# A decoder block on one core: output weights placed in the expert ring, index weights projected with the index keys, and two parts of the embedding product placed in the first expert turn

**Profile.** How to read it: one execution, slowest core, us unless ns; L and a number is a source line. 1 busy time by engine, 2 the same in 40 slices (tenths; PEclk the granted TensorE clock), 3 DMA queues, 4 the chain that set the end, 5 groups by cost and what they waited for, 6 DMA issues and landing times.

```text
span 1190.8 us, 13923 instructions
## 1 busy us (share of the span) xinstructions
PE 1129.0 (95%) x5541; PEld 490.5 (41%) x5541; DVE 267.1 (22%) x545; ACT 175.8 (15%) x283; POOL 50.8 (4%) x56
## 2 busy tenths in 40 slices
PE   8999999999999999999999999999999999999976
PEld 8999844333333333333333333333333333333335
DVE  3755113111111121111111111111111111111155
ACT  4446203000000000100000000000000000000045
POOL 0160020000000000000000000000000000000021
PEclk8999999999999999999999999999999999999989
DMA  8554875998999999999999999999999999999960
GB/s 263 167 175 171 349 265 204 398 419 309 418 418 417 417 418 417 418 418 418 418 418 418 418 418 418 418 418 418 418 418 417 418 418 418 418 418 418 418 254 36
DMA packets 94141, 437.89 MB, mean 368 GB/s; under 512 B 7940, under 2 KB 23816, under 8 KB 61320
## 3 DMA queue, kind: packets, MB, share of 16 engines
q1 hardware_dynamic: 93176, 434.19, 90.7%
q0 software_dynamic: 944, 3.41, 0.8%
HBM read 436.52 MB, written 1.05 MB: 367 GB/s over the span
## 4 chain that ended last, share of the span: by engine, by line
PE 50%; DMA 25%; SPq 18%; ACT 2%; DVE 2%; issue 2%; DVEq 0%; ACTq 0%
DMA ring<-in_exp_w 21%; PE bank L1255 14%; PE bank L1289 11%; SPq L285 10%; SPq L287 8%; PE bank L997 7%; PE bank L1226 3%; PE bank L1197 3%; DMA stream<-in_ple_gate_w 2%; PE bank L1151 2%; PE bank L1247 2%; PE bank L1204 1%; PE bank L1127 1%; PE bank L1116 1%; ACT work L605 1%
## 5 line engine op out<-in xcount | busy, mean ns | idle before, releaser
L1255 PE MATMUL bank<-ring,work 128*64 128x512 f32 x1408 | 319.6, 597 | 31.3 <-DMA ring<-in_exp_w 31.3
L1289 PE MATMUL bank<-ring,work 128*64 128x512 f32 x1024 | 227.8, 597 | 7.8 <-ACT work L605 7.8
L1255 PEld LDWEIGHTS bank<-ring,work 128*64 128x64 f32 x1408 | 95.5, 136 | 251.9 <-issue 158.7
L601 ACT ACTIVATE work<-work 128x512 f32<-128x512 f32 x32 | 20.2, 630 | 785.4 <-DVE work L883 785.4
L1289 PEld LDWEIGHTS bank<-ring,work 128*64 128x64 f32 x1024 | 70.9, 137 | 144.2 <-issue 128.8
L1255 PE MATMUL bank<-stream,work 128*64 128x512 f32 x512 | 112.6, 592 | 0.0
L892 DVE COPY work<-bank 128x512 f32<-128x512 f32 x32 | 22.1, 692 | 299.2 <-PE bank L1289 299.2
L880 DVE COPY work<-ident 128x64 f32 (+1 forms) x32 | 6.3, 195 | 360.7 <-PE bank L1255 360.7
L997 PE MATMUL bank<-parts 128*128 128x256 f32 x672 | 83.9, 289 | 0.0
L997 PEld LDWEIGHTS bank<-parts 128*128 128x128 f32 x672 | 83.4, 197 | 0.7 <-issue 0.7
L1255 PEld LDWEIGHTS bank<-stream,work 128*64 128x64 f32 x512 | 36.9, 137 | 73.0 <-issue 73.0
(11 more groups left out here) (203 smaller groups left out, 717.0 us busy)
## 6 DMA issues: line engine op xcount, KB each, us to landing
ring<-in_exp_w SPq DMA_DIRECT2D x304, 1024.0 KB, 22.4
stream<-in_exp_w SPq DMA_DIRECT2D x64, 1024.0 KB, 19.7
work<-in_exp_w SPq DMA_DIRECT2D x16, 1024.0 KB, 22.8
stream<-in_w_in SPq DMA_DIRECT2D x15, 1024.0 KB, 8.0
stream<-in_w_out SPq DMA_DIRECT2D x2, 2048.0 KB, 8.5
stream<-in_ple_gate_w SPq DMA_DIRECT2D x2, 2048.0 KB, 23.6
stream<-in_w_branch_pool SPq DMA_DIRECT2D x1, 2048.0 KB, 8.6
stream<-in_w_branch_attn SPq DMA_DIRECT2D x1, 2048.0 KB, 7.7
```

The costliest lines, as they stand in the source:

```text
L1255: last = mm(ps[q * SLOT:(q + 1) * SLOT, :], xgT[:, k % 4, k // 4, :], rows[:, n * HALF:(n + 1) * HALF], start=False, stop=(k == KD - 1), s ...
L1289: last = mm(y_ps[q * SLOT:(q + 1) * SLOT, :], actT[:, k % 4, k // 4, :], w2u[:, k % 2, q * HALF:(q + 1) * HALF], start=(k == 0), stop=(k = ...
```

**Timings so far.**

| what | value |
|---|---|
| time, median of 3 | 1193.64 us (1191.98 to 1194.21) |
| the profiled execution's span | 1190.8 us |
| TensorE busy | 1129.0 us (95%) |
| loads by the hardware queue | 434.19 MB, 90.7% of the DMA engines' span |
| chain of waits: TensorE, DMA, load queue | 50%, 25%, 18% |
| W1 product of one turn (first at 204.29 us) | 13.73 us |
| start of one turn to the next, third turn on | 27.97 us |
| ScalarE copy of one bank, 128x512 | 0.56 us mean |

**Computes.**

```python
# SEQ 256, D_MODEL 1024, 32 experts, top 4; all float32
h = _rmsnorm(x, norm1_g[i])
proj = h @ w_in[i]
u, q, k, v, qi, ki, wi, gates = jnp.split(proj, IN_SPLITS, axis=-1)
y_pool = _pool_mixer(u, pool_w[i], pool_scale[i]) @ w_branch_pool[i]
y_attn = _dsa_attention(q, k, v, qi, ki, wi) @ w_branch_attn[i]   # qi, ki, wi choose the keys
x = x + (g_pool * y_pool + g_attn * y_attn) @ w_out[i]
h2 = _rmsnorm(x, norm2_g[i])
# each token is weighted over 4 of 32 experts; w1 is 1024 x 2048, w2 is 1024 x 1024
x = x + _moe(h2, router_w[i], router_b[i], exp_w1[i], exp_b1[i], exp_w2[i], exp_b2[i])
hp = _rmsnorm(x, ple_norm_g[i])
x = x + jax.nn.sigmoid(hp @ ple_gate_w[i]) * (p[i] @ ple_proj_w[i])
return _rmsnorm(x, final_g)
```

**Modification.** The output weights go to ring buffers 4 to 7 as soon as the last gate product is done, instead of to `stream` behind the branch products. Expert 0's units 4 to 7 follow where the output product has finished with these buffers, and the odd expert's first four units take the places in the queue at which the output weights were. The index weights become 8 more rows of the index-key product, which are copied and turned by two small transposes behind `qi0`. The embedding parts 0 and 2 run behind the router logits, parts 1 and 3 in the first turn; the right half of their weights has a buffer of its own (`gain`), and the load of the last norm's gain waits for it. The first turn's expert bias products (`bias`) and the constant `pick` are placed earlier.

```diff
--- before.py
+++ after.py
@@ -51,10 +51,10 @@
     GW = 256
     GROUPS = [(C_KI, DH + NH), (C_QI, GW), (C_QI + GW, GW), (C_K, GW), (C_Q, GW), (C_Q + GW, GW),
               (C_U, GW), (C_U + GW, GW)] + [(C_G + GW * i, GW) for i in range(2 * D // GW)]
-    GROUP_STEPS = ["wi", "qi0", "qi1", "v", "q0", "q1", "u0", "u1"] + [f"g{i}" for i in range(2 * D // GW)]
-
-
-    SPLIT = [i for i, name in enumerate(GROUP_STEPS) if name not in ("wi", "v")]
+    GROUP_STEPS = ["ki", "qi0", "qi1", "v", "q0", "q1", "u0", "u1"] + [f"g{i}" for i in range(2 * D // GW)]
+
+
+    SPLIT = [i for i, name in enumerate(GROUP_STEPS) if name not in ("ki", "v")]
     NSPLIT = 3
     REST_ON_POOL = (5,)
     NSTREAM = 4
@@ -156,6 +156,8 @@
         poolw_sb = hn[:, 0, 0:NG * P].rearrange("p (g d) -> p g d", g=NG)
         bp_sb = stream[:, 0:2, :].rearrange("p a (c n) -> p (a c) n", n=D)
         ba_sb = stream[:, 2:4, :].rearrange("p a (c n) -> p (a c) n", n=D)
+        wout_sb = ring[:, 4:8, :].rearrange("p a (c n) -> p (a c) n", n=D)
+        wiT = work[DH:DH + NH, 6144:6144 + S]
         wide = stream[:, :, :].rearrange("p a (c n) -> p (a c) n", n=D)
 
 
@@ -164,7 +166,7 @@
         b2_halves = [work[0:E, 6144:6144 + HALF], work[0:E, 12352:12352 + HALF]]
         p_sb = cut(6144, 512).rearrange("p (t n) -> p t n", t=NT)
         pT = cut(6656, 512).rearrange("p (k s) -> p k s", k=2)
-        proj_sb = cut(10816, 2048).rearrange("p (k n) -> p k n", k=2)
+        proj_halves = [a.rearrange("p (k n) -> p k n", k=2) for a in (cut(10816, D), gain[:, :])]
         router_sb = cut(7168, KD * E).rearrange("p (k e) -> p k e", e=E)
         h2T = cut(8768, 2048).rearrange("p (k s) -> p k s", k=KD)
         square_dump = cut(7744, D)
@@ -206,7 +208,8 @@
         ring_in = [sem(f"ring_in{i}") for i in range(NRING)]
         ring_used = [sem(f"ring_used{i}") for i in range(NRING)]
         b2_high_in = sem("b2_high_in")
-        rb_in, router_in, b1_in, b2_in, p_in, proj_in = sem("rb_in"), sem("router_in"), sem("b1_in"), sem("b2_in"), sem("p_in"), sem("proj_in")
+        rb_in, router_in, b1_in, b2_in, p_in = sem("rb_in"), sem("router_in"), sem("b1_in"), sem("b2_in"), sem("p_in")
+        proj_in = [sem("proj_left_in"), sem("proj_right_in")]
         gain2_in, gain3_in, final_in = sem("gain2_in"), sem("gain3_in"), sem("final_in")
         plew_in = [sem("plew_low_in"), sem("plew_high_in")]
         branch_in = [sem("branch_pool_in"), sem("branch_attn_in")]
@@ -218,15 +221,15 @@
 
         STEPS = {
             "pe": (
-                "hT10 hT11 hT12 hT13 ki wi qi0 qi1 k v ix0e ix0o ix1a ix1b ix1c ix1d q0 q1 u0 u1 g0 g1 g2 g3 sc0e "
+                "hT10 hT11 hT12 hT13 ki qi0 wi qi1 k v ix0e ix0o ix1a ix1b ix1c ix1d q0 q1 u0 u1 g0 g1 g2 g3 sc0e "
                 "sc0o sc1a sc1b sc1c sc1d g4 g5 g6 g7 scaleT y1a y1b PT0a PT0b PT1a PT1b PT1c PT1d o0 o1 pT yp0 "
-                "yp1 yp2 yp3 ya0 ya1 ya2 ya3 wout0 wout_low hT20 hT21 wout1 hT22 hT23 logits ppj0 pos count ppj1 "
-                "combT ppj2 ppj3 b2 moe0 moe1 hT30 hT31 pg0 hT32 hT33 pg1 pg2 pg3").split(),
+                "yp1 yp2 yp3 ya0 ya1 ya2 ya3 wout0 wout_low hT20 hT21 wout1 hT22 hT23 logits ppj0 ppj2 pos count "
+                "combT ppj1 ppj3 b2 moe0 moe1 hT30 hT31 pg0 hT32 hT33 pg1 pg2 pg3").split(),
             "act": (
-                "root_a sq10 std10 sq11 std11 hT10 hT12 h_hi round0 ki0 ki1 round1 qi0 round2 round3 qi1 round4 "
+                "root_a sq10 std10 sq11 std11 hT10 hT12 h_hi round0 ki0 ki1 wiT round1 qi0 round2 round3 qi1 round4 "
                 "k0 k1 relu0 relu1 relu2 relu3 relu4 relu5 q0 round5 q1 round6 u0 round7 u1 round8 sg0 round9 sg1 "
                 "round10 sg2 round11 sg3 round12 exp0 sg4 round13 sg5 exp1 sg6 sg7 scale PT0a PT0b PT1a PT1b PT1c "
-                "PT1d o0 o1 pT root_b hT20 sq20 std20 hT22 sq21 std21 rexp0 rexp1 combT ppj0 ppj1 ppj2 ppj3 "
+                "PT1d o0 o1 pT root_b hT20 sq20 std20 hT22 sq21 std21 rexp0 rexp1 ppj0 ppj2 combT ppj1 ppj3 "
                 "gate_round0 gate_round1 gate_round2 gate_round3 hT30 hT31 gate_round4 gate_round5 gate_round6 "
                 "gate_round7 sq30 std30 hT32 hT33 sq31 std31 sgp0 sqf0 sgp1 sqf1 stdf0 sgp2 sqf2 sgp3 root_c sqf3 "
                 "stdf1").split(),
@@ -320,20 +323,28 @@
                 sp.wait_ge(*group_used(G - i))
             sp.dma_start(ba_sb, w_ba[0].rearrange("(c p) n -> p c n", p=P)).then_inc(branch_in[1], 16)
             sp.wait_ge(*done("pe", GROUP_STEPS[-1]))
-            for u in range(KD):
+            wo_v = w_out[0].rearrange("(k p) n -> p k n", p=P)
+            for i in range(2):
+                sp.dma_start(wout_sb[:, 4 * i:4 * i + 4, :], wo_v[:, 4 * i:4 * i + 4, :]).then_inc(wout_in[i], 16)
+            for u in range(4):
                 load_unit(0, u)
-            wo_v = w_out[0].rearrange("(k p) n -> p k n", p=P)
             sp.wait_ge(*done("pe", "yp3"))
-            sp.dma_start(wide[:, 0:4, :], wo_v[:, 0:4, :]).then_inc(wout_in[0], 16)
+            for u in range(2):
+                load_unit(1, u, odd=True)
             sp.wait_ge(*done("pe", "ya3"))
-            sp.dma_start(wide[:, 4:8, :], wo_v[:, 4:8, :]).then_inc(wout_in[1], 16)
+            for u in range(2, 4):
+                load_unit(1, u, odd=True)
             sp.wait_ge(*done("pool", "m3"))
             for u in range(KD, NRING):
                 load_unit(0, u)
-            for u in range(ODD):
-
-                sp.wait_ge(*done("pe", "wout_low" if u < NSTREAM // 2 else "wout1" if u < NSTREAM else "logits"))
-                load_unit(1, u, odd=True)
+            sp.wait_ge(*done("pe", "wout_low"))
+            for u in range(4, 6):
+                load_unit(0, u)
+            sp.wait_ge(*done("pe", "wout1"))
+            for u in range(6, KD):
+                load_unit(0, u)
+            sp.wait_ge(*done("pe", "logits"))
+            load_unit(1, 4, odd=True)
 
             for u in range(ODD):
                 sp.wait_ge(ring_used[u], 1)
@@ -454,7 +465,8 @@
                                 mix_tmp[:, i, :].rearrange("p (c s) -> p c s", c=2), ALU.add)\
                     .then_inc(*tell("pool", f"m{i}"))
 
-            g.dma_start(proj_sb, ple_proj_w[0].rearrange("(k p) n -> p k n", p=P)).then_inc(proj_in, 16)
+            proj_v = ple_proj_w[0].rearrange("(k p) (h n) -> p h k n", p=P, h=2)
+            g.dma_start(proj_halves[0], proj_v[:, 0, :, :]).then_inc(proj_in[0], 16)
             g.memset(b1_sb, 0.0).then_inc(*tell("pool", "b1_zero"))
             pool.wait_ge(*done("pe", "pT"))
             g.dma_start(b2_halves[0], exp_b2[0, :, 0:HALF]).then_inc(b2_in, 16)
@@ -465,9 +477,10 @@
             g.memset(pos[:, :, MAXIT:MAXIT + 1], -1.0)
             g.memset(gate[:, :, MAXIT:MAXIT + 1], 0.0).then_inc(*tell("pool", "endcol"))
             pool.wait_ge(*done("dve", "h23"))
+            g.dma_start(proj_halves[1], proj_v[:, 1, :, :]).then_inc(proj_in[1], 16)
+            g.dma_start(b2_halves[1], exp_b2[0, :, HALF:D]).then_inc(b2_high_in, 16)
+            pool.wait_ge(*done("pe", "ppj3"))
             g.dma_start(gain[:, :], ple_norm_g[0].partition_broadcast(P)).then_inc(gain3_in, 16)
-            pool.wait_ge(*done("pe", "ppj3"))
-            g.dma_start(b2_halves[1], exp_b2[0, :, HALF:D]).then_inc(b2_high_in, 16)
             pool.wait_ge(*done("pe", "b2"))
             g.dma_start(final_gain, final_g.partition_broadcast(P)).then_inc(final_in, 16)
             for k in range(1, KD, 2):
@@ -518,6 +531,7 @@
             round_group(0)
             evacuate("ki", kiT[0:DH, :], bank[4][0:DH, 0:S]).then_inc(*tell("act", "ki0"))
             evacuate("ki", kiT[DH:P, :], bank[4][0:DH, 0:S]).then_inc(*tell("act", "ki1"))
+            evacuate("ki", wiT, bank[4][DH:DH + NH, 0:S]).then_inc(*tell("act", "wiT"))
             round_group(1)
             evacuate("qi0", qiT[:, 0:2, :], pair(6)).then_inc(*tell("act", "qi0"))
             round_group(2)
@@ -586,27 +600,32 @@
                 act.wait_ge(*done("dve", "nm"))
                 a.activation(expl[:, t, :], lpad[:, t, 0:E], ACT.Exp, bias=least[:, t:t + 1]).then_inc(*tell("act", f"rexp{t}"))
 
+            def embedded(i):
+                evacuate(f"ppj{i}", ppj[:, i // 2, (i % 2) * HALF:(i % 2 + 1) * HALF], bank[[6, 7, 4, 5][i]][:, :])\
+                    .then_inc(*tell("act", f"ppj{i}"))
+
+            embedded(0)
+            embedded(2)
             act.wait_ge(gathered, 1)
             a.activation(xg_rows, xg_ps, ACT.Copy).then_inc(xg_ready, 1)
             evacuate("combT", combT, bank[1][0:E, 0:S]).then_inc(*tell("act", "combT"))
             act.wait_ge(xg_turned, 1)
             a.activation(xgT, xg_ps.rearrange("p (c q j) -> p c q j", q=2, j=SLOT), ACT.Copy).then_inc(xgT_ready, 1)
-            for i in range(4):
-                evacuate(f"ppj{i}", ppj[:, i // 2, (i % 2) * HALF:(i % 2 + 1) * HALF], bank[[6, 7, 4, 5][i]][:, :])\
-                    .then_inc(*tell("act", f"ppj{i}"))
-
```

(55 more changed lines are left out.)

**Estimate beforehand.** The load queue runs without a gap from about 290 us, so the end follows TensorE's time in the third expert turn. -0.6 - 2.2 - 2.9 + 4.1 = -1.6 us gives 1192.0 us, range 1189.0 to 1194.8.

**Outcome.** Run time stayed within half a per cent, up by 0.18%.

The kernel after takes 1195.84 us (median of 20 runs, 1191.99 to 1198.17), the kernel before beside it 1193.54 us (20 runs, 1190.71 to 1197.29). The ratio is 1.0018, 95% interval 1.0010 to 1.0027: slower by 0.18%. The profiled execution has a span of 1194.1 us, 3.3 more than the one of before.

What follows compares the result with a forecast made beforehand.

Steps and rivals of the forecast that it cites:

- index part: Between index keys and first query product: 32 index-weight products go, about 0.8 us gained, 0.2 us back for two transposes, -0.6 us.
- output weights: At the output product: loading into the ring during attention removes TensorE's 2.16 us of idle time, -2.2 us.
- way to the first turn of the expert loop: Ahead of the first turn: three embedding parts and half a bias product leave or move, position sums come later; -2.9 us.
- first turn: Inside the first expert turn: two embedding parts (3.4 us) and a wait of about 0.7 us come in, +4.1 us.
- TensorE's delay reaches the end: From the third expert turn on: a microsecond saved or lost ahead of it passes to the end nearly in full.
- The way to slower: Clock falls after TensorE idles 3.4 us behind the index keys, again around the selection: about 1196.5 us; slower's chance 0.08.
- the fourth term: Inside the first expert turn: two embedding parts and the wait for the last part's copy, +4.1 us.

**Why the prediction was wrong.**

The forecast was 1192.0 us against 1193.64, from four terms: index part -0.6 (32 small products go), output weights -2.2 (TensorE no longer waits for them), way to the first turn of the expert loop -2.9 (embedding products and half of a bias product leave it), first turn +4.1 (two embedding products and a wait come in). The measured change is +0.18%, 2.1 us or so, in the other direction. The two profiles show where. From the start of the index keys' product to that of the key product it is 2.8 us more (24.75 against 21.97), forecast -0.6. From there to the first W1 product it is 4.9 us less (165.15 against 170.07), forecast -5.1. From the first to the second W1 product it is 6.0 us more (37.02 against 30.99), forecast +4.1. The index keys' product itself begins 0.5 us earlier in the profile after, with the same work ahead of it in both kernels.

**Main cause: the index part.** It was booked as a gain of 0.6 us ("about 0.8 us is gained, 0.2 us goes back for the two transposes"), and this is the step that failed. With the index part alone undone (the index weights again 32 products of their own, ahead of the first query product) the kernel takes 0.9985 of the kernel before (0.9967 to 1.0002), and not 1.0018 (1.0010 to 1.0027): about 3.9 us. Most of it is a second gap. Each of the two query products needs a remainder of its split weights that VectorE computes. The prediction looked only at the first remainder, and not at what stands behind it in VectorE's program: the copy of the index weights, ahead of the second remainder. When the index weights were finished ahead of the first query product, that copy waited 0.41 us. Now they are turned behind that product, VectorE stands for 7.35 us with the second remainder behind it, and TensorE for 2.46 us. With the remainder put ahead of the copy that gap is gone, and the kernel took 1.0003 of the kernel before (0.9989 to 1.0018). The Trainium skill, page "PSUM — Partial Sum Buffer", section "Engine vs sequencer instructions", says that the queues of ScalarE, VectorE and GpSimdE are strict FIFO; by that rule the trace agrees, with 7.35 us of idle time ahead of a subtraction whose inputs were there.

The gain of 0.6 us was hardly there either. The 4.2 us of the 32 index products were measured partly at the lower clock; where all of it was at the full level they took 3.59 us, and in their place now stand 3.40 us of waiting for the first remainder and 0.21 us of transposes.

The clock adds to it, by how much is open. Both query products behind the two gaps ran in part at the 1.2 GHz level, 7.50 us each instead of 5.95 to 6.02. But in the profile of the kernel before, without a gap, they lost 2.5 us to the clock as well (14.29 us, 11.76 at the full clock), so between these two profiles this explains only about 0.5 us. In the mean over the executions the index part goes with a larger shortfall of the clock, that is, 1 less the mean granted clock of an execution, times its span: 12.5 us instead of 8.0 on top of the moved output weights, 13.1 instead of 10.8 in the whole change. Filling the first gap with products that nobody reads, the copy's order mended, brought the first query product from 7.49 to 6.02 us in the profile and the mean time from 1193.1 to 1191.6 us, a difference that isn't clear of noise.

**The output weights: right in kind, larger in size.** The prediction took 2.16 us of TensorE's idle time for the gain, and not the 8.96 us that the chain of waits books on the load (one long piece before 511 us that isn't TensorE's). From the key product to the first W1 product it takes 170.07 us before and 167.64 with the output weights' and index parts: 2.4 us. As time, the loads into the ring by themselves are worth more, 0.9956 of before or 5.2 us, because the mean shortfall of the clock is 8.0 us instead of 11.9. That gain was gone once the index part came on top (1.0002).

**The way to the first turn: -2.9 forecast, close to what was measured.** At full clock, between the profile with the output weights alone and the one with the embedding part as well, the stretch from the key product to the first W1 product goes from 166.77 to 163.46 us: -3.3. In the kernel after it is 165.15 us, as 5.21 us went to two embedding parts that take 3.52 at full clock.

**The first turn: +4.1 forecast, mis-sized.** At full clock the time from the first to the second W1 product goes from 29.67 to 34.06 us, +4.4, and this agrees with the forecast. In the profiles of before and after it goes from 30.99 to 37.02 us, +6.0: the stretch at the lower level behind it costs 1.3 us in the old order (30.99 - 29.67) and 3.0 in the new (37.02 - 34.06). So the embedding part is a loss of 1.1 us at full clock, much as forecast, and of 3.5 us in these profiles (from the key product to the second W1 product 202.17 against 198.63 us without it); with the embedding part alone undone, the kernel takes 1.0002 of before (0.9990 to 1.0014), about 1.9 us less than the whole change.

**That TensorE's delay reaches the end was right.** The second turn's W1 product is 3.39 us later in the profile after, the third's 3.39 us, and the span is 3.3 us longer; the load queue's last hole is still at 270 to 290 us.

**The way to slower: named, but it isn't what made the loss.** The prediction told of a lower clock behind the new gap, and the same again around the selection, for about 1196.5 us, and gave slower 0.08. Behind the gaps the low stretches are there, 0.84 and 0.86 from 20 to 30 and from 30 to 40 us; the kernel before has 0.72 and 1.00, hardly less in all. Around the selection, 185 to 200 us, both kernels have 0.89. Only in the first turn is there more of it, 0.83 against 0.91, and that is most of the 1.9 us by which the fourth term was too small. That 1195.84 lies near 1196.5 is chance: nothing in that figure stands for the second gap of 2.46 us. The Trainium skill, page "TensorE: Matmul & The Clock Gate", Part 1, says that TensorE's clock follows its recent activity and that the monitor doesn't start anew with a kernel, so the switch comes at other points from run to run; by that rule the scatter of one kernel should go with the clock, and the executions agree: 1192.0 us at 0.992, 1198.2 us at 0.987.

The parts don't add up exactly. By ratios, the index part costs 5.5 us on top of the moved output weights, the embedding part 3.5 us on top of the same, and both together 7.4 instead of 9.0. The difference is within the intervals; it may be noise, or come from low stretches that move when the program is shifted.

**What to carry to other kernels.**

When a product is moved behind another, look at every instruction that waits for it, and at what stands behind that instruction in its engine's program: here a copy of 0.17 us held up a remainder and cost 2.46 us. Work taken off TensorE gains only as far as the next operand is ready: 3.59 us of products left, and 3.40 us of waiting came in their place. Compare a part's cost at the same clock level, before and after, before the clock is named as its cause. With a mean clock beside each execution, split a small difference into the clock's shortfall and the rest before it is explained.

**What the runs showed of the hardware.**

The scatter of one kernel, 1192.0 to 1198.2 us, follows the granted clock nearly one to one: a straight line through the 20 executions of the kernel after has a slope of 0.98 us per us of shortfall, and without the shortfall they scatter by 0.4 instead of 1.6 us (standard deviation). For the 31 of the kernel before the slope is 0.93, and 0.7 of 1.6 us is left; in the other groups it is 0.73 to 1.33.

The lower clock doesn't need an idle TensorE. In the kernel before, read in steps of 1 us, TensorE is busy without a gap from 13 us on, and the granted clock is 0.92 from 18 to 19 us and 0.50 from there to 25 us: it falls among the index weights' 128x8 products and rises inside the query product. It falls again near 223 us, behind the `b2` product of 32 rows, with TensorE busy from 215 to 235 us throughout. The kernel with the output weights alone has the same instructions at both places and neither fall in its profile. What decides between the two is left open.

Nor is it shown that a gap brings the clock down. All four profiles with the unfilled gap of 3.40 us have the clock at 0.50 within about 1.5 us of the query product's start behind it, and the one in which the gap was filled stays at 1.00. But of the three kernels without that gap, two have a low stretch at the same place. Behind the gap of 2.46 us the three profiles that have it all show one.
